# Pair 0 takes the round trip through HBM as well, and the first output sums change places in a FoX and retention trunk step

**Profiler page.** How to read it: one execution, slowest core, us unless ns; L and a number is a source line. 1 busy time by engine, 2 the same in 40 slices (tenths; PEclk the granted TensorE clock), 3 DMA queues, 4 the chain that set the end, 5 groups by cost and what they waited for, 6 DMA issues and landing times.

```text
span 749.7 us, 13199 instructions; the slowest of 8 cores (743.4 to 749.7 us)
## 1 busy us (share of the span) xinstructions
PE 736.6 (98%) x5573; PEld 723.8 (97%) x5573; DVE 346.2 (46%) x714; ACT 206.1 (27%) x402; POOL 116.0 (15%) x151
## 2 busy tenths in 40 slices
PE   9899999999999999999999999999999999999996
PEld 8799999999999999999999989999999999999996
DVE  4855504045678453244484845747535234331012
ACT  4831101012323122213354434443433301110000
POOL 0344314130000012001024215033120000000000
PEclk9999999999999999999999999999999999999999
DMA  8981433475222693295034446253547998888850
GB/s 230 307 237 53 115 119 119 141 207 168 75 64 66 207 295 107 82 270 158 29 112 128 135 94 179 81 150 110 182 149 238 285 307 276 289 283 289 287 207 30
DMA packets 36794, 128.53 MB, mean 171 GB/s; under 512 B 5096, under 2 KB 5672, under 8 KB 36736
## 3 DMA queue, kind: packets, MB, share of 16 engines
q1 hardware_dynamic: 30384, 109.01, 46.5%
q0 software_dynamic: 5632, 16.74, 7.6%
q10 hardware_dynamic: 720, 1.95, 0.9%
HBM read 120.00 MB, written 7.68 MB: 170 GB/s over the span
## 4 chain that ended last, share of the span: by engine, by line
PE 84%; DMA 6%; DVE 5%; POOL 2%; ACT 1%; issue 1%; SPq 0%; DVEq 0%; ACTq 0%
PE psum L1443 40%; PE psum L1460 19%; PE psum L1688 8%; PE psum L1611 8%; DMA x<-in_x_t 2%; DMA moved<-turns 2%; PE psum L1561 2%; PE psum L1756 2%; DVE rs L975 1%; DMA out_state<-state 1%; PE psum L1694 1%; POOL moved L618 1%; PE psum L1737 1%; DMA turns<-turned 1%; PE psum L1738 1%
## 5 line engine op out<-in xcount | busy, mean ns | idle before, releaser
L1460 PE MATMUL psum<-h,wk 128*128 128x384 f32 (+1 forms) x576 | 97.4, 329 | 0.0
L1460 PEld LDWEIGHTS psum<-h,wk 128*128 128x128 f32 x576 | 96.6, 188 | 0.6
L1688 PE MATMUL psum<-wv,h 128*128 128x256 f32 (+1 forms) x768 | 95.5, 284 | 0.3 <-DVE v L1236 0.3
L1688 PEld LDWEIGHTS psum<-wv,h 128*128 128x128 f32 x768 | 93.6, 188 | 0.6 <-DVE v L1236 0.6
L1443 PE MATMUL psum<-h_own,ring 128*128 128x136 f32 x656 | 78.8, 279 | 0.0
L1443 PEld LDWEIGHTS psum<-h_own,ring 128*128 128x128 f32 x656 | 77.4, 190 | 0.5 <-ACT rs L704 0.4
L1460 PE MATMUL psum<-h,w_hi 128*128 128x384 f32 (+1 forms) x288 | 70.7, 329 | 0.0
L1460 PEld LDWEIGHTS psum<-h,w_hi 128*128 128x128 f32 x288 | 50.5, 188 | 0.5 <-issue 0.4
L1460 PE MATMUL psum<-h,w_lo 128*128 128x384 f32 (+1 forms) x144 | 47.1, 327 | 0.0
L1611 PE MATMUL psum<-s_hi,hf_hi 128*128 128x384 f32 (+1 forms) x128 | 40.5, 317 | 0.0
L1611 PE MATMUL psum<-s_hi,hf_lo 128*128 128x384 f32 (+1 forms) x128 | 39.6, 310 | 0.0
(11 more groups left out here) (287 smaller groups left out, 1224.1 us busy)
## 6 DMA issues: line engine op xcount, KB each, us to landing
ring<-in_w_common SPq DMA_DIRECT2D x71, 512.0 KB, 5.1
ring<-in_w_ret SPq DMA_DIRECT2D x66, 512.0 KB, 5.8
late<-in_w_common SPq DMA_DIRECT2D x54, 512.0 KB, 5.2
turns<-turned POOLq DMA_DIRECT2D x10, 512.0 KB, 3.0
moved<-turns POOLq DMA_DIRECT2D x40, 128.0 KB, 4.1
x<-in_x_t SPq DMA_DIRECT2D x7, 544.0 KB, 14.5
hf<-in_x_rows SPq DMA_DIRECT2D x6, 576.0 KB, 3.8
table<-in_table POOLq DMA_DIRECT2D x4, 512.0 KB, 5.2
```

What stands on the lines that cost most here:

```text
L1460: last = mm(out, a[:, c, :], mem["h"][:, b, c, t0:t0 + w], start=(c == 0 and m == 0), stop=(c == DC - 1 and m == 2))
L1688: last = mm(bank(b, n), mem["h"][:, k, c, t * P:(t + 1) * P], mem["wv"][:, a, c, 0:n], start=(c == 0 and m == 0), stop=(c == DC - 1 and m ...
```

**Old kernel.**

| | us |
|---|---|
| median of 3 runs | 750.72 |
| profiled execution, its own time | 751.48 |
| span of core 1, the slowest | 749.7 |
| spans of the 8 cores | 743.4 to 749.7 |
| TensorE busy | 736.6 (98%) |
| VectorE, ScalarE, GpSimd busy | 346.2, 206.1, 116.0 |
| chain that ended last, share on TensorE | 84% |
| mean granted clock of TensorE by core | 0.996 to 0.998 |

**Computes.**

```python
# FoX branch, 16 heads of 64, per query block, prompt frames
s = einsum('bqhd,bkhd->bhqk', q_block, k) * scale
s = s + (c_block[..., :, None] - c[:, :, None, :])        # c = cumsum(logf)
s = where(kpos <= qpos, s, -inf)
p = softmax(s, axis=-1)
o = einsum('bhqk,bkhd->bqhd', p, v)
# retention branch, sampled frames: the part of the old state
o_old = einsum('bnhk,hn,bhkv->bnhv', q, q_dec, state)
```

**Change tried.** Pair 0 joins MOVED. Of the three value tiles of group 1 that stood before the first pair, two move into the stage of pair 0, between its keys and its value product; the 16 transposes of pair 0 on TensorE and the split out of PSUM go. The staging tiles of both heads become one tensor, `raw`, in such an order that each quarter of both heads is fetched by one load: four loads of twice the size in place of eight, for every moved pair. Head 0's high and low probabilities trade places, and the reads of the output sums follow. The old state's product moves from behind the scores of head 2 to ahead of them, behind the keys of head 3.

```diff
--- before.py
+++ after.py
@@ -45,7 +45,7 @@
 QUARTERS = P // QUARTER
 HF, DF = 16, 64
 PAIRS = HF // 2
-MOVED = range(1, PAIRS - 2)
+MOVED = range(PAIRS - 2)
 MOVE_BEHIND = 3
 SPLITS = [sum(2 if q in MOVED else 4 for q in range(p)) for p in range(PAIRS + 1)]
 TURNS = [sum(0 if q in MOVED else 4 for q in range(p)) for p in range(PAIRS + 1)]
@@ -131,7 +131,9 @@
 GROUPS = PAIRS // 2
 VW = 2 * P
 BEFORE, QUERY = -1, -1
-ENTRIES = [[(0, t) for t in (7, 0, 1, 2, 3, 4, 5, 6, 8)] + [(1, 0), (1, 1), (1, 2)], [(1, 3), (QUERY, 2)]]
+AHEAD = 1
+ENTRIES = [[(0, t) for t in (7, 0, 1, 2, 3, 4, 5, 6, 8)] + [(1, t) for t in range(AHEAD)],
+           [(1, 1), (QUERY, 2), (1, 2), (1, 3)]]
 for _p in range(1, PAIRS - 2):
     _t = (0, 1, 2, 3) if _p % 2 == 0 else (7, 4, 5, 6, 8)
     _e = [(_p // 2 + 1, t) for t in _t]
@@ -194,7 +196,7 @@
 
 
 def b_scores(i):
-    return B_SCORES + 3 * i + GATES[i][0] + (i == HR - 1)
+    return B_SCORES + 3 * i + GATES[i][0] + (i >= HR - 2)
 
 
 def b_gate(o):
@@ -215,7 +217,7 @@
 LAST = [max((v for v in range(u) if SLOT[v] == SLOT[u]), default=-1) for u in range(len(UNITS))]
 
 
-B_OLD = b_sample(HR - 2) + 1
+B_OLD = b_gate(GATES[HR - 3][1] - 1) + 1
 B_TURNED = b_sample(HR - 1) + 1
 
 
@@ -300,13 +302,9 @@
     at[0] = base
     place("probs1", [P, 2, QUARTERS, TILES, QUARTER], F32R)
     at[0] = base
-    place("turned1", [P, SEQ]); place("moved1", [P, SEQ])
+    place("raw", [P, 4, SEQ])
     at[0] = base
-    place("e", [P, 2, SEQ])
-    probs_at = at[0]
-    place("turned0", [P, SEQ]); place("moved0", [P, SEQ])
-    at[0] = probs_at
-    place("probs0", [P, 2, QUARTERS, TILES, QUARTER], F32R)
+    place("e", [P, 2, SEQ]); place("probs0", [P, 2, QUARTERS, TILES, QUARTER], F32R)
     blocks_at = at[0]
     place("v", [P, 3 * TILES, 2, 2, DF], F32R)
     place("c_s", [P, SKEYS], F32R); place("v_s", [P, D])
@@ -468,12 +466,13 @@
     pair_blocks = lambda g, t: (HOME[2 * g, t], HOME[2 * g + 1, t])
     v_tile = lambda g, t, m: (lambda lo, hi: mem["v"][:, lo:hi + 1:hi - lo, :, m, :])(*pair_blocks(g, t))
     probs = lambda a: mem["probs1" if a else "probs0"]
-    turned = lambda a: mem["turned1" if a else "turned0"]
-    moved = lambda a: mem["moved1" if a else "moved0"]
-    probs_flat = lambda a, m: probs(a)[:, m].rearrange("p i t n -> p (i t n)")
+    part = lambda a, m: m if a else 1 - m
+    turned = lambda a: mem["raw"][:, 0 if a else 3, :]
+    moved = lambda a: mem["raw"][:, 2 - a, :]
+    probs_flat = lambda a, m: probs(a)[:, part(a, m)].rearrange("p i t n -> p (i t n)")
 
     def probs_turned(a, m, t0):
-        return probs(a)[:, m, :, t0:t0 + 4, :].rearrange("p i t n -> p t i n")
+        return probs(a)[:, part(a, m), :, t0:t0 + 4, :].rearrange("p i t n -> p t i n")
     LAST_Y = U_VS[HR - 1][NV - 1]
     K_DONE = lambda p, s: NS * (2 * HR + p) + s + 1
 
@@ -610,12 +609,12 @@
             k = MOVED.index(p)
             for a in range(2):
                 pool.wait_ge(e_turned, 2 * k + a + 1)
-                pool.dma_start(turns[k, a], turned(a)[:]).then_inc(e_stored, 16)
+                pool.dma_start(turns[k, 1 - a], turned(a)).then_inc(e_stored, 16)
             pool.wait_ge(e_stored, 32 * (k + 1))
-            for a in range(2):
-                blocks = turns[k, a].rearrange("(i q) (j n) -> j q i n", i=QUARTERS, j=QUARTERS)
-                for j in range(QUARTERS):
-                    pool.dma_start(moved(a)[quarter(j)].rearrange("q (i n) -> q i n", i=QUARTERS), blocks[j]).then_inc(e_moved, 16)
+            blocks = turns[k].rearrange("s (i q) (j n) -> j q s i n", i=QUARTERS, j=QUARTERS)
+            for j in range(QUARTERS):
+                pool.dma_start(mem["raw"][quarter(j), 1:3, :].rearrange("q s (i n) -> q (s i) n", i=QUARTERS), blocks[j])\
+                    .then_inc(e_moved, 16)
 
         values_out(0)
         pool.wait_ge(logf_ready, 1)
@@ -850,7 +849,7 @@
         prep(SPLIT.index(U_K[1]))
         act.wait_ge(logf_out, 16)
         act.wait_ge(lf_ready, 2)
-        for t in range(3):
+        for t in range(AHEAD):
             tile_hi(1, t)
 
         def exp(p, a):
@@ -891,9 +890,9 @@
                 prep(SPLIT.index(U_K[p + 2]))
                 for n, (g, t) in enumerate(ENTRIES[p + 1]):
                     if p in MOVED and n == MOVE_BEHIND:
-                        act.wait_ge(e_moved, 2 * 16 * QUARTERS * (MOVED.index(p) + 1))
+                        act.wait_ge(e_moved, 16 * QUARTERS * (MOVED.index(p) + 1))
                         for a in range(2):
-                            nc.scalar.activation(probs_flat(a, 0), moved(a)[:], ACT.Copy).then_inc(p_rounded, 1)
+                            nc.scalar.activation(probs_flat(a, 0), moved(a), ACT.Copy).then_inc(p_rounded, 1)
                     entry_hi(g, t)
                 if p in (1, 3):
                     for u in U_V[p + 3:p + 5]:
@@ -904,7 +903,7 @@
             act.wait_ge(pv_done, p + 1)
             if p >= 1:
                 act.wait_ge(o_ready, 2 * p)
-            nc.scalar.activation(mem["o_part"][:], bank(7).rearrange("p (a m n) -> p a m n", a=2, m=2)[half(1), :, 0, :], ACT.Copy)\
+            nc.scalar.activation(mem["o_part"][:], bank(7, 2 * P, P)[half(1)].rearrange("p (a n) -> p a n", a=2), ACT.Copy)\
                 .then_inc(o_crossed, 1)
 
 
@@ -1103,11 +1102,11 @@
         for i in range(HR - 1):
             weigh(i)
             weigh_sample(i)
-            if i == HR - 2:
+            products(i + 1)
+            gates(i)
+            if i == HR - 3:
                 wait_done(dve, U_ST[-1])
                 nc.vector.tensor_copy(mem["old_rows"][:], bank(shared(B_OLD), VW)).then_inc(bank_free, 1)
-            products(i + 1)
-            gates(i)
 
         def hf_rest(f):
             dve.wait_ge(hf_rounded, f + 1)
@@ -1319,7 +1318,7 @@
                 row_scale(2 * p + a, mem["e"][:, a, :])
                 if p in MOVED:
                     dve.wait_ge(e_scaled, 2 * p + a + 1)
-                    nc.vector.transpose(turned(a)[:].rearrange("p (j t n) -> p t j n", j=QUARTERS, n=QUARTER), mem["e"][:, a, :])\
+                    nc.vector.transpose(turned(a).rearrange("p (j t n) -> p t j n", j=QUARTERS, n=QUARTER), mem["e"][:, a, :])\
                         .then_inc(e_turned, 1)
             if p + 1 < PAIRS:
                 keys_lo(p + 1)
@@ -1334,7 +1333,7 @@
                     if p in MOVED and n == MOVE_BEHIND:
                         for a in range(2):
                             dve.wait_ge(p_rounded, SPLITS[p] + a + 1)
-                            nc.vector.tensor_tensor(probs_flat(a, 1), moved(a)[:], probs_flat(a, 0).bitcast(F32), ALU.subtract)\
+                            nc.vector.tensor_tensor(probs_flat(a, 1), moved(a), probs_flat(a, 0).bitcast(F32), ALU.subtract)\
                                 .then_inc(p_split, 1)
                     entry_lo(g, t)
                 if p in (1, 3):
@@ -1342,11 +1341,11 @@
                         rest(SPLIT.index(u))
 
             dve.wait_ge(o_crossed, p + 1)
-            parts = bank(7).rearrange("p (a m n) -> p a m n", a=2, m=2)[half(0)]
-            nc.vector.tensor_tensor(mem["o_part"][:], parts[:, :, 1, :], mem["o_part"][:], ALU.add).then_inc(o_stepped, 1)
+            parts = bank(7).rearrange("p (b n) -> p b n", n=P)[half(0)]
+            nc.vector.tensor_tensor(mem["o_part"][:], parts[:, 0:4:3, :], mem["o_part"][:], ALU.add).then_inc(o_stepped, 1)
             dve.wait_ge(o_stepped, p + 1)
             for a in range(2):
-                nc.vector.tensor_tensor(mem["o_fox"][half(a), p, 0:OWN_P], parts[:, a, 0, :], mem["o_part"][:, a, :], ALU.add)\
+                nc.vector.tensor_tensor(mem["o_fox"][half(a), p, 0:OWN_P], parts[:, 1 + a, :], mem["o_part"][:, a, :], ALU.add)\
                     .then_inc(o_ready, 1)
 
 
@@ -1587,14 +1586,14 @@
         for i in range(HR - 1):
             scores(i)
             sample_scores(i)
-            if i == HR - 2:
-                old_state()
             keys(i + 1, 1)
             if i == 0:
                 pe.wait_ge(own_normed, 1)
             gates(i)
             if i + 2 < HR:
                 keys(i + 2, 0)
+            if i == HR - 3:
+                old_state()
         scores(HR - 1)
         gates(HR - 1)
         sample_scores(HR - 1)
```

**Predicted.** The prediction took TensorE to bound the kernel where the change acts. It summed 1.8 - 0.4 + 1.5 + 1.2 to about 4 us of gain in the slowest core, giving 746.8 us, range 744.0 to 750.8.

**After the run.** The kernel now needs 0.5% less time.

| | before | after |
|---|---|---|
| median, us | 752.47 (749.98 to 860.99, 10 runs) | 747.63 (746.87 to 749.91, 10 runs) |
| ratio, 95% interval | | 0.995 [0.9933, 0.9967] |
| span of core 1, the slowest in both traces | 749.7 | 746.0 |
| spans of the 8 cores | 743.4 to 749.7 | 741.5 to 746.0 |

The kernel is 0.5% faster, with an interval clear of 1. Each experiment is compared with the kernel before on its own chip, and stretches of the traces only where their granted clock is the same.

What follows compares the result with a forecast made beforehand.

Steps and rivals of the forecast that it cites:

- The 16 transposes leave TensorE, 1.8 us: Pair 0 on TensorE: removing its 16 transposes, a third of 5.7 us of overlapping records, saves about 1.8 us.
- Pair 0's shorter stage needs no wait, or under 1 us: Stage of pair 0: 10.5 us of work behind its keys covers fetch and 3.5 us of splits; no wait, or under 1.
- few other transfers: Stage of pair 0: little other DMA traffic, so turned blocks are fetched 17 to 19 us after its keys start.
- 1.4 us of gain: Pair 0's trade: the forecast sum's 1.8 us for removed transposes, less 0.4 us for the wait ahead of its scores.
- The wait ahead of pair 0's scores, 0.4 us: Ahead of pair 0's scores: one 2.9 us tile left, GpSimd's copy ends 3.2 us after it starts; 0.4 us wait.
- Four loads end the issuing 1 to 2 us sooner: Each moved stage: four loads for eight end issuing 1 to 2 us sooner, taking away most of 1.9 us of waits.
- What the removed waits are worth, 1.5 + 1.2 us in the slowest core: Value products' waits: most of 1.9 us idle goes, plus 1 to 1.8 us from slow matmuls behind; summed as 1.5 + 1.2.
- The old state's move frees some tenths: Old state's product: moving it frees at most some tenths of a us, its weights having a whole key projection to land.
- The other side, 753 us, if a load for both heads took twice as long to issue: Strongest counter-case: bytes land later, pair 0 waits 2 to 3 us, pairs 2 and 4 as before; no separate chance given.

**Why the prediction was right, and which of its steps were not.**

The main cause of the gain is that both heads' blocks are fetched by four loads instead of eight, which takes away the waits of TensorE ahead of the value products of pairs 2 and 4. With eight loads put back in the changed kernel and all else kept, the ratio to the kernel before was 1.0014 [0.9989, 1.0039], where the whole change gave 0.995 [0.9933, 0.9967]. With pair 0 taken back to TensorE and the four loads kept, no core waited ahead of a value product, and the time was 768.22 us against 772.28 of the kernel before on that chip (six of 8 runs at 767.4 to 768.3 us, against 16 of 23 at 770.1 to 773.6).

**Time and range.** 746.8 us was forecast, 744.0 to 750.8, and 747.63 measured. The forecast gain was 4 us; the spans of core 1, the slowest in both traces, differ by 3.7 us (749.7 and 746.0). The parts are not those of the forecast, and that the total came out is in part luck.

**The 16 transposes leave TensorE, 1.8 us.** Right, a little too high: their matmuls went from 5.7 to 3.8 us, and in a core whose stage of pair 0 had no wait (with the split moved one entry ahead) the stage was 1.6 us shorter, 26.29 us against 22.22 and two tiles of 2.85.

**Pair 0's shorter stage needs no wait, or under 1 us.** The sum counted none, and this step failed. Six cores waited 0.97 us, one 1.31 and the slowest 1.89. Two things were left out. First, ScalarE takes pair 0's blocks only after it has read the third entry of the stage, and in this stage only one tile, 2.86 us of TensorE, comes behind that, against 0.38 us for the tile, 1 us for rounding and 2.4 us for the split. Second, the loads were put at 17 to 19 us after the start of the keys, in a stage said to have "few other transfers". They landed after 18.9 to 20.3 us in seven cores and after 20.9 in core 1 (377.05 less 356.12), where the DMA engines were 92% busy from 368 to 378 us. With the split moved one entry ahead, the wait fell only to 0.0 to 0.8 us in seven cores and to 1.44 in core 1. So pair 0's trade gave 0.4 us in six cores, less 0.27 us for the wait ahead of its scores, and cost core 1 0.5 + 0.27 us, where 1.4 us of gain was forecast.

**The wait ahead of pair 0's scores, 0.4 us.** It was 0.27 us in every core, near the 0.3 that the forecast's own rows give (3.2 less 2.9).

**Four loads end the issuing 1 to 2 us sooner.** Right: 2.35 us instead of 4.38. But an earlier end of the issuing is not an earlier landing by as much in each stage. From first issue to last packet, the loads of pairs 2 and 4 took 9.6 us on the mean of 8 cores before and 7.6 after; to their landing it was 10.6 and 8.7. In pairs 1, 3 and 5 the landing came after 8.7 us before and 8.6 after. In core 1, pair 2, the weight loads came in force 7 us after the first issue; 204 of the 256 packets of 4 KB had moved by then before, and 250 after. By the Trainium skill, DMA: Bandwidth & Descriptors, section Issuing engines are not separate DMA queues, transfers of all engines run on the same 16 DMA engines and interleave. The trace agrees that they interleave: in one microsecond of that fetch before the change 21 packets of GpSimd's queue and 45 of the weights' moved. The same section of the Trainium skill calls the time for initiating a DMA usually small relative to the DMA. One load here held GpSimd 0.55 us, at a median of 4.1 us to its landing, but the eight of one fetch 4.38 us of 11.8, and there the measurement decides.

**What the removed waits are worth, 1.5 + 1.2 us in the slowest core.** The mechanism was right and the size too small: 154.80 to 150.78 us from pair 1's scores to pair 6's, 4.0 us; on the mean of the cores 152.67 to 150.84, 1.8 us. Idle time in core 1 was only 1.91 us of it. Its granted clock fell to half, 1.2 GHz, at 443.5 us for 3.41 us, after the wait of 1.72 us that ended at 442.2, and matmuls of the scores in that stretch started 0.43 us apart instead of 0.23; that costs about 1.7 us (an estimate, 3.41 / 2). The last 0.4 us are tenths around the waits: core 6 lost 0.45 us before, with 0.08 us of idle time on record. No other core lost its clock in these pairs, so the 4.0 us hold for core 1 in this pair of traces only; the waits of the cores on the mean are worth the 1.8 us.

**The old state's move frees some tenths.** Right: 98.05 to 97.68 us, 0.37 us, the same in all cores.

**The other side, 753 us, if a load for both heads took twice as long to issue.** It did not: 0.59 us for 256 KB, 0.55 for 128.

The sum in core 1: -4.0 (waits of pairs 1 to 5) + 0.5 (pair 0's stage, tiles taken out) + 0.3 (ahead of its scores) - 0.4 (old state) = -3.6 us. What lies outside these stretches adds 0.2 and takes 0.3, which makes 3.7. The right total comes of two misses of 1.3 and 2.1 us that go against each other: the waits were worth more, pair 0 gave nothing.

What stays open: whether the saved issue time or the size of the loads carries the gain, and why the eight loads came late in pairs 2 and 4 (with eight loads put back, in pair 3 too) and hardly in the others. A run that kept four loads and stretched their issuing with four loads of 32 bytes slowed the transfers themselves, 848.13 us against 816.86, and decides nothing on it.

**What to carry to other kernels.**

Where an engine issues many small transfers of one round trip, and the consumer waits for the last, place the two sides in memory so that one load serves both; then read stage by stage what it gave, as here the same 2 us of issuing moved the landing by 1.9 us in two stages and by 0.1 us in three. When work is moved into a shorter stage, lay the whole chain against what is left in that stage, the in-order work of the engine that takes the data included: here 3.8 us of reading, rounding and splitting stood against one tile of 2.86 us. A stage that shows its least time in a core without a wait (150.79 us here) gives what the waits cost in the others, more truly than their idle time.

**What the runs showed of the hardware that was not expected.**

- A load's cost on GpSimd hardly depends on its size: 0.51 us for 32 bytes, 0.55 for 128 KB, 0.59 for 256 KB (0.62 between the small ones).
- Four copies of 32 bytes from HBM to HBM between four loads of 256 KB stretched the loads from 6.6 to 8.7 us to 11.1 to 17.4 us from first issue to last packet, though issuing grew by 2.1 us only. Why is open.
- Waits of TensorE of like length were followed by the half clock or not. In the stages of the pairs, one of 1.72 us was followed by 3.41 us at half the granted clock, and so was one of 1.99 us (core 4 of the kernel with eight loads put back, from 381.6 us, after a wait that ended at 380.5). Waits of 1.89 us (core 1 after the change) and 1.71 us (core 0 with eight loads put back) were not. In the first 10 us of the kernel, waits of 2.66 us (core 3 before) and 2.73 us (core 1 after) were, and one of 2.05 us (core 5 after) was not. So a wait of under 2 us cost about 1.7 us more, or nothing, and no run shows what decides it.
